# Opening of a two-layer decoder trunk written anew up to the first gating

## The edit

x of the second tile is issued by GpSimd on the queue of the weights, behind those of q, with semaphores of its own; before, SyncE issued it once ScalarE had squared the first tile. The second layer's row and vector constants move from ScalarE's queue to behind the weights of u. ScalarE squares all eight parts of the first tile and takes the reciprocal root before the two sine passes. Block 0 projects into banks 6 and 7 in place of 2 and 3, and the first tile's pool inputs, pooled sums and pool maps use 6 and 7 as well. The order of the first tile on PE, ScalarE and VectorE is written anew: kv and q of block 3 now come before the pool inputs, and `warm` counts change from 40, 8, 16, 44, 8, 10, 12, 14 after the first kv to 24, 8, 14, 12, 24. Nothing else of the computation changes.

```diff
@@ -250,6 +250,7 @@
...
+        self.d_cr = sem("d_rows_first_layer")
...
@@ -264,6 +265,7 @@
...
+        self.d_x1 = [sem("d_x1_%d" % h) for h in range(3)]
...
 
 def qk_bank(l, o):
 
-    return 6 if (l, o) == (0, 2) else 2
+    return 6 if (l, o) in ((0, 0), (0, 2)) else 2
+
+
+def pool_bank(l, tau, b):
+
+    return 6 if (l, tau) == (0, 0) else b
 
 
...
-            take(2, 3)
+            take(pool_bank(l, tau, 2), pool_bank(l, tau, 2) + 1)
+        b = pool_bank(l, tau, 2)
         ready(l, jobs[k])
         h, h0 = h_of(m, l, jobs[k])
...
@@ -716,65 +725,64 @@
         norm(n_mix(0, 0), 6, 8, 2)
         warm(0, 64)
         kv(0, 0)
-        warm(0, 40)
         kv(0, 1)
+        warm(0, 24)
+        kv(0, 2)
         q(0, 1)
-        kv(0, 2)
+        q(0, 2)
+        tr(0, 0)
+        kv(0, 3)
+        q(0, 3)
+        norm(n_mix(0, 1), 0, 2, 1)
         warm(0, 8)
-        tr(0, 0)
+        tr(0, 1)
+        warm(0, 14)
+        scores(0, 1, 0)
+        norm(n_mix(0, 1), 2, 3, 1)
+        scores(0, 1, 1)
         pool_in(0, 0, 0)
+        pv(0, 1)
         pool_in(0, 0, 1)
-        q(0, 2)
+        norm(n_mix(0, 1), 3, 4, 1)
+        at(0, 1)
         pool_in(0, 0, 2)
-        tr(0, 1)
-        warm(0, 16)
-        scores(0, 1, 0)
-        norm(n_mix(0, 1), 0, 1, 1)
-        scores(0, 1, 1)
-        q(0, 3)
-        pv(0, 1)
-        kv(0, 3)
+        tr(0, 2)
+        norm(n_mix(0, 1), 4, 5, 1)
+        warm(0, 12)
+        scores(0, 2, 0)
+        u(0, 0, 0)
+        norm(n_mix(0, 1), 5, 6, 1)
+        scores(0, 2, 1)
+        u(0, 0, 1)
+        norm(n_mix(0, 1), 6, 7, 1)
+        pv(0, 2)
+        norm(n_mix(0, 1), 7, 8, 1)
         pooled(0, 0)
-        warm(0, 44)
-        tr(0, 2)
-        norm(n_mix(0, 1), 1, 4, 1)
-        warm(0, 8)
-        scores(0, 2, 0)
-        norm(n_mix(0, 1), 4, 6, 1)
-        u(0, 0, 0)
-        scores(0, 2, 1)
-        norm(n_mix(0, 1), 6, 7, 1)
-        u(0, 0, 1)
-        norm(n_mix(0, 1), 7, 8, 1)
-        at(0, 1)
-        pv(0, 2)
+        warm(0, 24)
+        tr(0, 3)
+        pool_map(0, 0, 0, 6)
+        pool_map(0, 0, 1, 7)
+        scores(0, 3, 0)
         gate(0, 0, 0)
-        warm(7, 10)
-        tr(0, 3)
-        pool_map(0, 0, 0, 2)
-        warm(7, 12)
-        at(0, 2)
-        warm(7, 14)
-        scores(0, 3, 0)
-        pool_map(0, 0, 1, 3)
+        scores(0, 3, 1)
         gate(0, 0, 1)
         gate(0, 0, 2)
-        scores(0, 3, 1)
+        at(0, 2)
+        pv(0, 3)
         q(0, 4)
+        kv(0, 4)
+        at(0, 3)
+        gate(0, 0, 3)
+        branch(0, 0, 0)
+        gate(0, 0, 4)
         sgu(0, 0)
-        kv(0, 4)
-        pv(0, 3)
-        gate(0, 0, 3)
-        gate(0, 0, 4)
-        branch(0, 0, 0)
-        gate(0, 0, 5)
-        at(0, 3)
+        branch(0, 0, 1)
         kv(0, 5)
         q(0, 5)
-        branch(0, 0, 1)
+        branch(0, 0, 2)
         tr(0, 4)
+        gate(0, 0, 5)
         gate(0, 0, 6)
-        branch(0, 0, 2)
         pool_in(0, 1, 0)
         scores(0, 4, 0)
         pool_in(0, 1, 1)
...
@@ -1163,6 +1171,8 @@
         for c in range(c0, c1):
             if n % 11 == 0:
                 a.wait_ge(m.d_x0[c // 2], 16 * (l + 1))
+            elif n == n_mix(0, 1):
+                a.wait_ge(m.d_x1[x_part(c)], 16)
             else:
                 a.wait_ge(m.d_xn[n % 2][x_part(c)], loads(n))
             k = sums_before(n)
@@ -1184,7 +1194,7 @@
 
     def loads(n):
 
-        return 16 * sum(1 for q in range(n + 1) if q % 11 and q % 2 == n % 2)
+        return 16 * sum(1 for q in range(2, n + 1) if q % 11 and q % 2 == n % 2)
 
     def log(n, b):
...
@@ -1330,74 +1342,70 @@
     a.dma_start(out=m.posi[:], in_=m.posw_d).then_inc(m.d_ct, 16)
     a.dma_start(out=m.invf[:], in_=m.invf_d).then_inc(m.d_ct, 16)
     a.dma_start(out=m.vecs[:, 0], in_=m.vecs_d[0]).then_inc(m.d_cv, 16)
-    a.dma_start(out=m.rows[:, 0], in_=m.rows_d[0]).then_inc(m.d_cs, 16)
-    a.dma_start(out=m.rows[:, 1], in_=m.rows_d[1]).then_inc(m.d_cs, 16)
-    a.dma_start(out=m.vecs[:, 1], in_=m.vecs_d[1]).then_inc(m.d_cs, 16)
-    a.dma_start(out=m.hv, in_=m.hv_d).then_inc(m.d_cs, 16)
-    for l in range(2):
-        a.dma_start(out=m.brep[:, l], in_=m.brep_d[l]).then_inc(m.d_cs, 16)
+    a.dma_start(out=m.rows[:, 0], in_=m.rows_d[0]).then_inc(m.d_cr, 16)
     a.wait_ge(m.v_ini, 1)
-    squares(n_mix(0, 0), 0, 6)
+    squares(n_mix(0, 0), 0, 8)
+    rsqrt(n_mix(0, 0), 2)
     a.wait_ge(m.v_ini, 12)
     a.activation(out=m.sinT[:], in_=m.trig[:, 2, :].rearrange("p (a b) -> p a b", a=NBLK), func=AF.Sin).then_inc(m.a_ini, 1)
     a.wait_ge(m.v_ini, 13)
     a.activation(out=m.cosT[:], in_=m.trig[:, 3, :].rearrange("p (a b) -> p a b", a=NBLK), func=AF.Sin).then_inc(m.a_ini, 1)
-    squares(n_mix(0, 0), 6, 8)
-    rsqrt(n_mix(0, 0), 2)
-    a.wait_ge(m.d_cs, 16 * 6)
-    for k in range(2):
-        a.activation(out=m.esink[:, k, :], in_=m.esink[:, k, :], func=AF.Exp).then_inc(m.a_ini, 1)
-    a.wait_ge(m.a_ini, 4)
+    a.wait_ge(m.d_cr, 16)
+    a.activation(out=m.esink[:, 0, :], in_=m.esink[:, 0, :], func=AF.Exp).then_inc(m.a_ini, 1)
+    a.wait_ge(m.a_ini, 3)
 
     def first_tile():
         v_copy(0, 0)
         squares_qk(0, 0)
         v_copy(0, 1)
         vgate_copy(0, 1)
-        squares_qk(0, 1)
-        tr(0, 0)
         v_copy(0, 2)
         vgate_copy(0, 2)
-        squares(n_mix(0, 1), 0, 1)
+        squares_qk(0, 1)
+        squares(n_mix(0, 1), 0, 2)
+        tr(0, 0)
+        squares(n_mix(0, 1), 2, 3)
+        vgate_copy(0, 3)
+        squares(n_mix(0, 1), 3, 4)
         squares_qk(0, 2)
         tr(0, 1)
+        exp(0, 1, 0)
+        exp(0, 1, 1)
+        squares(n_mix(0, 1), 4, 6)
+        v_copy(0, 3)
+        squares_qk(0, 3)
+        at(0, 1)
+        tr(0, 2)
+        exp(0, 2, 0)
+        squares(n_mix(0, 1), 6, 7)
+        exp(0, 2, 1)
+        squares(n_mix(0, 1), 7, 8)
         pool_in(0, 0)
-        exp(0, 1, 0)
-        squares(n_mix(0, 1), 1, 3)
-        exp(0, 1, 1)
-        squares(n_mix(0, 1), 3, 5)
-        vgate_copy(0, 3)
-        v_copy(0, 3)
+        log(n_mix(0, 1), 1)
+        root(n_mix(0, 1))
         pooled(0, 0)
-        squares_qk(0, 3)
-        tr(0, 2)
-        squares(n_mix(0, 1), 5, 7)
-        exp(0, 2, 0)
-        squares(n_mix(0, 1), 7, 8)
-        exp(0, 2, 1)
-        log(n_mix(0, 1), 1)
-        at(0, 1)
-        root(n_mix(0, 1))
+        tr(0, 3)
+        pool_map(0, 0, 0, 6)
+        pool_map(0, 0, 1, 7)
+        exp(0, 3, 0)
+        gate(0, 0, 0)
+        exp(0, 3, 1)
+        gate(0, 0, 1)
+        at(0, 2)
+        a.wait_ge(m.d_cs, 16 * 5)
+        a.activation(out=m.esink[:, 1, :], in_=m.esink[:, 1, :], func=AF.Exp).then_inc(m.a_ini, 1)
         u(0, 0)
         vgate_gelu(0, 0)
-        tr(0, 3)
         a.wait_ge(m.t_mn, 16)
         vgate_squares(0, 0)
-        at(0, 2)
-        gate(0, 0, 0)
-        pool_map(0, 0, 0, 2)
-        exp(0, 3, 0)
-        exp(0, 3, 1)
-        pool_map(0, 0, 1, 3)
-        gate(0, 0, 1)
         gate(0, 0, 2)
         v_copy(0, 4)
+        squares_qk(0, 4)
+        at(0, 3)
+        gate(0, 0, 3)
+        gate(0, 0, 4)
         vgate_copy(0, 4)
-        squares_qk(0, 4)
-        gate(0, 0, 3)
         vgate_copy(0, 5)
-        at(0, 3)
-        gate(0, 0, 4)
         v_copy(0, 5)
         squares_qk(0, 5)
         tr(0, 4)
...
@@ -1905,9 +1913,9 @@
         v.wait_ge(m.d_ws, 16 * (l + 1))
         v.tensor_tensor(out=m.wsT[:], in0=m.wsT[:], in1=m.maskc[:].unsqueeze(1).broadcast_to([128, 4, 128]), op=ALU.mult).then_inc(m.v_lay, 1)
 
+    v.memset(m.Vaug[:], 1.0).then_inc(m.v_lay, 1)
     norm0(0)
-    v.memset(m.Vaug[:], 1.0).then_inc(m.v_lay, 1)
-    v.wait_ge(m.a_ini, 4)
+    v.wait_ge(m.a_ini, 3)
 
     def first_tile():
         weigh(0, 0)
@@ -1922,36 +1930,39 @@
         normed(0, 1)
         sums_qk(0, 2)
         weigh(0, 2)
-        rope_mul(0, 2)
         v.wait_ge(m.d_cp, 16 * 5)
         mask(0, 1, 0)
         mask(0, 1, 1)
+        rope_mul(0, 2)
+        rope_add(0, 2)
         pv(0, 1)
-        rope_add(0, 2)
         normed(0, 2)
         weigh(0, 3)
         sums_qk(0, 3)
         rope_mul(0, 3)
+        mask(0, 2, 0)
         rope_add(0, 3)
-        mask(0, 2, 0)
         mask(0, 2, 1)
         normed(0, 3)
-        mask_ws(0)
         pv(0, 2)
         v.wait_ge(m.t_x, 1)
-        norm(n_mix(0, 1), 0, 5)
+        norm(n_mix(0, 1), 0, 4)
+        mask(0, 3, 0)
+        norm(n_mix(0, 1), 4, 6)
+        mask(0, 3, 1)
+        norm(n_mix(0, 1), 6, 8)
+        mask_ws(0)
+        pv(0, 3)
         vgate_sums(0, 0)
         vgate_weigh(0, 0)
-        norm(n_mix(0, 1), 5, 8)
+        weigh(0, 4)
+        sums_qk(0, 4)
         vgate_normed(0, 0)
-        mask(0, 3, 0)
-        mask(0, 3, 1)
+        rope_mul(0, 4)
+        v.wait_ge(m.a_ini, 4)
+        v.wait_ge(m.d_cs, 16 * 5)
         sgu_bias(0, 0)
         sgu(0, 0)
-        pv(0, 3)
-        weigh(0, 4)
-        sums_qk(0, 4)
-        rope_mul(0, 4)
         rope_add(0, 4)
```

(35 more changed lines are left out.)

## What the kernel has to compute

```python
def reference(x, positions, norm1, w_in, ..., w_down):      # x (2, 8192, 1024), 2 layers
    for l in range(DEPTH):
        h = rms_norm(x, norm1[l])
        z = h @ w_in[l]
        x_pool, q, k, v, u_s, v_s, gates = jnp.split(z, splits, axis=-1)
        y_a = pool_mixer(x_pool, w_pool[l], pool_scale[l]) @ w_proj_a[l]
        q = apply_rope(rms_norm(q, q_norm[l]), cos, sin)
        k = apply_rope(rms_norm(k, k_norm[l]), cos, sin)
        y_b = swa_attention(q, k, v, sinks[l]) @ w_proj_b[l]      # window 128, 8 q heads, 2 kv heads
        y_c = spatial_gating(u_s, v_s, w_s[l], b_s[l], sgu_v_norm[l]) @ w_proj_c[l]
        g = jax.nn.sigmoid(gates)                                 # three gates of width 1024
        merged = g[:, :, 0] * y_a + g[:, :, 1] * y_b + g[:, :, 2] * y_c
        x = x + merged @ w_out[l]
        h = rms_norm(x, norm2[l])
        gate, val = jnp.split(causal_dwconv(h @ w_up[l], conv_w[l], conv_b[l]), 2, axis=-1)
        x = x + (jax.nn.silu(gate) * val) @ w_down[l]
    return x
```

## Baseline

| | |
|---|---|
| median of 3 runs | 1855.74 us |
| profiled execution, its own time | 1854.91 us |
| span of its slowest core (core 3) | 1853.9 us |
| spans of the 8 cores | 1850.6 to 1853.9 us |
| TensorE (PE) busy | 1819.8 us, 98% |
| VectorE (DVE) busy | 1389.0 us, 75% |
| ScalarE (ACT) busy | 889.2 us, 48% |
| PE busy in the windows 0 to 10, 10 to 20, 20 to 30, 30 to 40 us | 0.94, 9.18, 4.97, 7.64 us |
| PE busy in the windows 60 to 70, 70 to 80 us | 7.30, 10.00 us |
| share of the span on the chain that ended last | PE 96%, DMA 2% |

### One profiled run, no edit

One profiled execution on the slowest core, in us unless ns is written; L12 is line 12 of the kernel. 1 busy time (PEld: TensorE's weight loads), 2 busy tenths in 40 slices (PEclk: granted clock), 3 DMA queues, 4 the chain that ended last, 5 costly groups with the idle time before them and its releaser, 6 DMA issues.

```text
span 1853.9 us, 37235 instructions; the slowest of 8 cores (1850.6 to 1853.9 us)
## 1 busy us (share of the span) xinstructions
PE 1819.8 (98%) x11728; PEld 1049.1 (57%) x11728; DVE 1389.0 (75%) x2624; ACT 889.2 (48%) x1523; POOL 178.1 (10%) x167
## 2 busy tenths in 40 slices
PE   6999999999999999999999999999999999999999
PEld 4575555556555555555555755555575555555555
DVE  4877777776796959595977877777669696969594
ACT  3564453443463626262644644535436363636362
POOL 3211001012200000000113110110120000000000
PEclk9999999999999999999999999999999999999999
DMA  9963222308994030302964433133299811121202
GB/s 189 173 133 82 88 55 76 100 18 187 186 188 130 2 116 1 113 5 70 183 144 92 90 86 94 36 90 93 60 189 195 168 56 56 56 55 55 56 18 60
DMA packets 134605, 178.06 MB, mean 96 GB/s; under 512 B 37264, under 2 KB 104080, under 8 KB 134416
## 3 DMA queue, kind: packets, MB, share of 16 engines
q0 software_dynamic: 32000, 63.68, 21.8%
q1 hardware_dynamic: 101120, 111.30, 21.4%
q10 hardware_dynamic: 1296, 0.69, 0.2%
HBM read 197.88 MB, written 34.64 MB: 125 GB/s over the span
## 4 chain that ended last, share of the span: by engine, by line
PE 96%; DMA 2%; issue 1%; DVE 1%; ACT 1%; POOL 0%; DVEq 0%; SPq 0%; ACTq 0%; POOLq 0%
PE ps L687 34%; PE ps L638 18%; PE ps L700 17%; PE ps L672 6%; PE ps L656 6%; PE ps L507 3%; PE ps L494 3%; PE ps L521 2%; PE ps L624 2%; DMA Wq<-wq 1%; PE ps L544 1%; PE ps L558 1%; DMA xA<-xw 0%; PE ps L475 0%; PE ps L590 0%
## 5 line engine op out<-in xcount | busy, mean ns | idle before, releaser
L687 PE MATMUL ps<-hF,Wup 128*128 128x438 bf16 (+3 forms) x3520 | 638.2, 342 | 0.0
L1881 DVE SCALAR_TENSOR_TENSOR acc<-ps,vecs_s,acc 128x436 f32<-128x436 f32 (+3 forms) x880 | 526.8, 650 | 31.3 <-ACT acc L1321 28.7
L1321 ACT ACTIVATE acc<-ps,vecs_s 128x436 f32<-128x436 f32 (+3 forms) x440 | 307.9, 702 | 428.7 <-PE ps L687 427.6
L687 PEld LDWEIGHTS ps<-hF,Wup 128*128 128x128 bf16 x3520 | 341.4, 97 | 293.4
L638 PE MATMUL ps<-hM,Wgp 128*128 128x384 bf16 (+3 forms) x2304 | 389.0, 313 | 1.1 <-ACT th L1311 1.0
L700 PE MATMUL ps<-gT,Wdn 128*128 128x436 bf16 (+3 forms) x1760 | 318.8, 341 | 0.0
L638 PEld LDWEIGHTS ps<-hM,Wgp 128*128 128x128 bf16 x2304 | 222.1, 98 | 121.9 <-issue 4.7
L700 PEld LDWEIGHTS ps<-gT,Wdn 128*128 128x128 bf16 x1760 | 169.9, 97 | 143.8 <-issue 0.5
L1849 DVE SCALAR_TENSOR_TENSOR th<-th,ps 128x384 f32<-128x384 f32 (+3 forms) x288 | 148.9, 518 | 99.3 <-PE ps L656 93.0
L1311 ACT ACTIVATE th<-ps 128x384 f32<-128x384 f32 (+3 forms) x288 | 130.7, 463 | 146.8 <-PE ps L638 102.2
L1899 DVE TENSOR_TENSOR xf<-ps,xf 128x436 f32<-128x436 f32 (+3 forms) x80 | 47.6, 597 | 155.7 <-PE ps L700 142.9
(11 more groups left out here) (152 smaller groups left out, 1502.0 us busy)
## 6 DMA issues: line engine op xcount, KB each, us to landing
Wup<-wup POOLq DMA_DIRECT2D x44, 512.0 KB, 30.1
Wgp<-wgp POOLq DMA_DIRECT2D x16, 1024.0 KB, 29.1
x<-xr SPq DMA_DIRECT2D x72, 192.0 KB, 2.1
Wdn<-wdn POOLq DMA_DIRECT2D x16, 704.0 KB, 64.2
xr<-xw SPq DMA_DIRECT2D x40, 192.0 KB, 5.2
xf<-x SPq DMA_DIRECT2D x32, 218.0 KB, 3.1
x<-xf SPq DMA_DIRECT2D x32, 218.0 KB, 2.1
xf<-x SPq DMA_DIRECT2D x32, 205.0 KB, 3.7
```

Of the source, the lines that this page charges most:

```text
L687: i = t.matmul(ps[:, b, 0:w], lhsT=m.Wup[j][:, gv, kc, :], rhs=m.hF[:, kc, 0:w], start=(kc == 0), stop=(kc == 7))
L1321: a.activation(out=m.acc[:, v % 3, gv, 0:w], in_=ps[:, (2 * v + gv) % 5, 2:2 + w], func=AF.Identity, scale=m.vecs[:, l, 62 + ch * 3 + 2:62 ...
L1881: v.scalar_tensor_tensor(out=acc, in0=ps[:, (2 * q + gv) % 5, k:k + w], scalar=m.vecs[:, l, 62 + ch * 3 + k:62 + ch * 3 + k + 1], in1=acc, ...
```

## Expected

TensorE, busy without a gap after an opening that waits for weights, was taken as the bound; a 3.6 us lead at block 1's q plus 3.2 us from fewer warm matmuls gave 6.8 us, so 1849 us, range 1843 to 1857.

## Measured

Change in run time: +0.21%.

The changed kernel is slower by a little: 1858.68 us (median of 21 runs) against 1855.36 us for the kernel before (21 runs), a ratio of 1.0021 with a 95% interval of 1.0014 to 1.0028. The two profiled executions show the same: the slowest core spans 1858.2 us against 1853.9 us. Executions in which one half of the chip ran at a lower clock are left out of every ratio here, and the intervals of ratios are 95% intervals.

A forecast was written before the change was run, and what follows sets the result against it.

The forecast's parts named there:

- What brings the first gating forward reaches the end one for one: After the opening: TensorE is busy without a gap, so any lead at the first gating arrives whole at the end.
- the small waits would stay as they were: Between attention, pooling and ScalarE: small waits stay about as they are, the condition for the 6.8 us gain.
- Wq lands up to 7.7 us earlier: Opening: with the second tile's x queued behind the weights, Wq's landing gets back up to 1.57 MB / 203 GB/s = 7.7 us.
- The normed input comes 1.8 us earlier, and block 1's kv falls into the stretch of low clock (3.6 us): Opening: input earlier by sine pass and wait, 0.71 + 1.08 us; block 1's kv takes 3.6 us in place of 1.9.
- A lead of 3.6 us at block 1's q, and 3.2 us from fewer warm matmuls, 6.8 us in all: First tile: block 1's q at 33 us against 34.84, block 2's kv (1.8 us) done; warm matmuls 112 to 58.
- No gate weight becomes late: Weight loads: total weight bytes don't change, and no gate weight was seen becoming late.
- The way to slower: idling with a half clock after it: Second tile's x lands later; PE idles twice some 5 us, half clock after each (about 2 us each): 1863 us.

## Looking back

### Why the prediction was wrong

Forecast were 1849 us, 1843 to 1857 us and a gain of 6.8 us; measured were 1858.68 us and a loss, a ratio of 1.0021. **The main cause is the order behind the first gating. The new order of ScalarE puts the gelus of u and of the vgate behind block 3's exps and the first two gates, so the gelu table is loaded at 63.29 us although all else has moved forward (it was 61.28 us before). A chain starts there: the two gelus, squares and sums, GpSimd's power, a product, the spatial gate's matmuls, and a copy that frees a bank of PSUM for block 5's kv. TensorE's lead of 6.2 us runs into it, stands in three waits of 5.4 to 6.0 us in sum, and runs block 4's q and block 5's kv behind them at half clock: 9.4 us lost between 64 and 84 us.** Putting the gelus early, with the other engines' orders fitted to it and with the same loads and warm matmuls, brought the ratio from 1.0021 to 0.9994, that is 5.0 us back. That the chain holds the kv is shown by shortening one link: with GpSimd's power at 1.16 us in place of 2.87 us, block 5's kv started 9.8 us behind block 4's q in place of 11.7 us. That its head is the main part, and not the other orders changed with it, is read from the traces; no run moved the gelus alone.

The steps, one by one:

- *What brings the first gating forward reaches the end one for one.* This is the step that failed, together with the clause that the small waits would stay as they were. The first gate piece did start 3.7 us earlier (57.99 for 61.66 us), and from the first output projection on the two kernels take the same 1726.3 and 1726.6 us. But between the two lies a stretch, from 70 to 82 us, that TensorE filled without a wait before only because the chain on ScalarE, VectorE and GpSimd was finished in time. I took "busy without a gap" as a property of the stretch. It was a property of the old order. The row to ask for was ScalarE's: which of its instructions between the gating and block 5's kv move with TensorE, and which do not.
- *Wq lands up to 7.7 us earlier.* Right in kind. It came 5.2 us earlier by the start of block 1's q (29.62 for 34.84 us), and putting x of the second tile back on SyncE's queue alone cost 3.7 us by the ratios.
- *The normed input comes 1.8 us earlier, and block 1's kv falls into the stretch of low clock (3.6 us).* Both sizes missed, and the low clock did not come. The first kv came 3.0 us earlier, and the wait ahead of it shrank from 5.03 to 1.48 us. The granted clock of 20 to 30 us was then 1.00 on all eight cores (before, 0.73 on the slowest and 0.66 to 1.00 on the others), and fifteen kv matmuls took 2.76 us. Block 1's q started at 29.6 us where I had put 33.
- *A lead of 3.6 us at block 1's q, and 3.2 us from fewer warm matmuls, 6.8 us in all.* With block 2's kv (1.73 us) already done, the lead at that q was 5.2 + 1.7 = 6.9 us; it was 6.2 us at 64 us. That 6.2 is near the 6.8 of the forecast is luck, as its terms missed in both directions: the first was half of what was measured, and the 3.2 us of the second, and 0.7 us more, went into waits before the gating and a stretch from 41 to 46 us at a granted clock of 0.66 on that core. Four of the other cores had 1.00 there.
- *No gate weight becomes late.* Held: TensorE waits for no gate weights between 55 and 130 us.
- *The way to slower: idling with a half clock after it.* That was the mechanism, in another place. I looked for two waits of 5 us for x of the second tile. Three waits of 1 to 2.4 us (on the cores with complete records) for the spatial gate's chain did it. With 96 warm matmuls in those waits the granted clock of 64 to 84 us rose from 0.74 to 1.00 and the ratio fell to 0.9997, so some 4.5 us of the loss are the clock's by the ratios, with 2 to 3 us of uncertainty either way.

The Trainium skill, page "ScalarE: Activation LUTs", section "Table sets: the hidden batching unit", advises to batch calls by set. The trace agrees that order decides here: the changed kernel loads a table at 59.25 us for the first gate's tanh, at 63.29 us for the gelu and at 87.94 us for the next exp, each 1.28 us, where the kernel before has two (61.28 and 67.04 us) in the same work. The last of the three is on the chain that ended last, and TensorE waits 0.74 us behind it.

### What to carry to other kernels

An engine that is busy without a gap says that its inputs came in time in the old order, not that it sets the pace: before crediting a lead, follow the next buffer it must wait for through the other engines, and see whether the first instruction of that chain moves forward too. A wait that the profile puts down to one instruction may be the end of a long chain; mending its last link took 0.6 us from one wait and the next one grew by 0.9 us. Where waits of a microsecond or two can't be removed, a few dozen warm matmuls in them can hold the clock, worth some 4.5 us here. An order that takes tanh, gelu and exp in turn can cost a table load more than one that groups them: look at where each load falls.

### What the runs showed of the hardware

The lower clock came after much shorter waits than the 5.03 us in the kernel before, and not in every core alike. Behind the wait ahead of block 4's q (1.05 or 1.06 us on the six cores whose records are complete) seven of the eight cores of the changed kernel ran that q at about half speed (3.15 to 3.46 us for eight matmuls, 3.19 us for seven), while core 6 took 1.89 us behind a wait of 1.05 us. With VectorE's order altered all eight cores took block 4's q at full speed behind the same wait. So the length of that wait alone does not decide it, and no run here shows what does. The Trainium skill, page "TensorE: Matmul & The Clock Gate", Part 1, states two clocks, 1.2 and 2.4 GHz, and that the cold stretch differs from run to run of the same kernel. The traces agree on two levels: seven matmuls of 512 columns take 3.19 us at the one and 1.67 us at the other. Each kernel has one trace here, so they show the cold stretch differing between the cores of one execution and not between executions.

GpSimd's power on 128 partitions took 1.16 us for one column and 2.87 us for twelve in the same place, and in other places 0.72 to 0.96 us for two, 1.95 to 2.62 us for ten and 2.28 us for twelve.

A table load of ScalarE shows as 1.28 us in every record here. The Trainium skill, page "ScalarE: Activation LUTs", section "What ACT_TABLE_LOAD costs", states about 1283 ns for the load and about 1380 ns for a drain, 2.66 us for every switch. The traces agree on the load and show no second part: in the changed kernel the instruction before the gelu's load ends at 63.27 us, the load starts at 63.29 us and the gelu at 64.58 us. The measurement decides.
